# Maxima over the partitions of the samples' scores: from GpSimd's all-reduce to TensorE (turn, spread) and VectorE

## The chip, the cores and the metric

The kernel runs on one core of one Trainium2 chip. The metric is the device time of one execution in microseconds (us). The times are a median of three executions; the profile is one more execution, recorded with the hardware profiler. The engines are named as the profile names them: PE is TensorE, DVE is VectorE, ACT is ScalarE, POOL is GpSimd, SP is SyncE (here it only issues DMAs).

## The reference, cut to what matters

Two layers are applied to a prompt of 256 tokens and to 8 samples that each decode one token with a past of 2048. Each layer is a half-weighted SwiGLU, a token mixer with four head groups (A to D), and a second SwiGLU. The change touches group A (latent attention) and group B (windowed attention) of the samples, where a softmax needs the largest score of each head over all keys:

```python
# group A, one sample: lat_all is the paged cache and the new row, kn its keys, 4 heads
s = (jnp.einsum('nqhd,nkhd->nhqk', qn, kn) + jnp.einsum('nqhr,nkr->nhqk', qr, kr)).astype(jnp.float32) * MLA_SCALE
p = jax.nn.softmax(s, axis=-1).astype(lat.dtype)
ctx = jnp.einsum('nhqk,nkc->nqhc', p, lat)
# group B, one sample: three strided windows of 129 keys each
s = jnp.einsum('qhd,qjhd->hqj', q, kg).astype(jnp.float32) * B_SCALE
p = jax.nn.softmax(s, axis=-1).astype(v.dtype)
```

Groups C (mLSTM) and D (HGRN2) update a matrix state for every sample; their elementwise products are done by POOL beside the attention of the samples.

## The kernel before, in words

All data is 32-bit. Per layer the program runs a SwiGLU, the projections and the prompt's mixers, then the stage of the samples (`latent_samples` on PE and on DVE, and the loop over `b` on ACT), and a second SwiGLU. Every engine has its own hand-written list of instructions, and semaphores that count up tie them together; there is no scheduler. An engine carries out its list in order, so an instruction that waits holds all that stand behind it.

In the stage of the samples the loop `b` goes over the 8 samples and `g` over a sample's 16 pages of 128 keys, four pages to a step `c`. For each page PE turns the latent page (L1741), ACT copies it, PE multiplies it by the key weights and the absorbed query (L2140), ACT squares the key part of a pair of pages and copies the scores (L1004, L1007), and DVE sums the squares (`page_sums`, L1475). The keys lie on the 128 partitions, the pages and heads along the row. The later steps of a sample are spread over the next ones, so that in sample `b` these run too:

- DVE at `g == 2`: `latent_shift(b-2)` (L1461 to L1465) subtracts the maximum of sample b-2, then `latent_scores(b-1)` finishes the scores of sample b-1 (L1449, L1452) and takes their maximum along the row (L1454, semaphore `latent_max`). L1452 also gives the semaphore `kr_taken`, which PE awaits at `c == 2` of the same sample before it turns the rotary keys.
- POOL: `partition_all_reduce` (L635) takes the maximum of `lmx[:, 0, :]` over the 128 partitions and writes it to all of them (`latent_max_all`), which `latent_shift` awaits. The same is done once for the windows of group B (L646, `wmx`, `window_max_all`).
- ACT at `c == 1`: the exponentials of sample b-2 (`exps`); DVE at `g == 6` their sum; PE at `c == 3`: `values(b-2)` (L2027); DVE at `g == 12` `take_values(b-2)`; PE at `c == 0` of the next sample `value_sum` (L2036, L2037).
- DVE from sample 3 on: the products of the windows' keys with the query (`window_keys`, L1630) and their sums (`window_scores`), by a fixed table two in samples 3, 5 and 6 and one in samples 4 and 7; in sample 7 at `g == 8` the windows' maximum along the row (`window_max`, L1641).

POOL's list in this stage is: the last gathers of latent pages, then the eight reductions in order of the samples; behind the third stand the state products of group D (`state_d_decay`, `state_d_products`, L493 to L503), behind the fifth those of group C (`state_c_decay`, `state_c_products`, L511 to L527), behind the seventh the reduction for the windows. Group D's products await `state_m`, which DVE gives at the end of sample 2; DVE sums them at the end of sample 4 (L1521) and those of group C at the end of sample 6.

Behind the last sample come, on PE, `value_sum(5)`, `state_sums`, and then eight tiles of the output projection (`out_tile`, L2193) with the rest of the samples' work between them.

## Time and profile before

| | |
|---|---|
| three timed executions | 1741.20, 1742.39 (median), 1743.86 us |
| span of the profiled execution | 1744.7 us |
| PE busy | 1633.6 us, 94% of the span |
| DVE, ACT, POOL busy | 759.5 us (44%), 327.8 us (19%), 216.5 us (12%) |
| mean granted clock of PE | 0.973 of full |
| chain that ended last | PE 78%, "issue" 7%, DVE, POOL and ACT 3% each |
| reductions on POOL | L635 x16, 6.8 us busy, 136.7 us idle before them; L646 x2, 0.9 us |

The profile gives the span of its execution, from the first to the last instruction, and no other time of it; it is 2.3 us above the median of the timed ones. PE is nearly always busy, so what matters is where it is not. "Idle before" is the time an engine stood still ahead of an instruction; where the profile finds no event that ended it, it writes "issue". The stage of the samples lies at 458 to 636 us of the span in the first layer and at 1320 to 1500 us in the second.

### The profile page before, as it was taken

The page shows a single profiled execution, that of the slowest core. Times are in us where ns is not written, and L with a number is a line of the kernel's source. Part 1 is how long each engine was busy: PE and PEld are TensorE (multiplying, and loading weights), DVE is VectorE, ACT ScalarE, POOL GpSimd, SP SyncE. Part 2 cuts the span into 40 slices and gives each one's busy share as a digit, 9 for nine tenths or more (in the row PEclk, how much of TensorE's full clock was granted, in tenths as well). Part 3 has the DMA queues.
Part 4 walks back from the last instruction along what each step waited for, and adds up shares of the span by engine and source line. Part 5 has one row for each costly group of instructions (what it writes and reads, how often), then busy time and mean ns, then how long its engine had stood idle before and what let it go on. Part 6 is the DMA issues. An engine that isn't in the chain of part 4 may idle for free.

```text
span 1744.7 us, 25840 instructions
## 1 busy us (share of the span) xinstructions
PE 1633.6 (94%) x9098; PEld 1324.5 (76%) x9098; DVE 759.5 (44%) x1408; ACT 327.8 (19%) x852; POOL 216.5 (12%) x283
## 2 busy tenths in 40 slices
PE   6999999999878899999979999999998779999998
PEld 5888885768756778888868888766686567788887
DVE  4444213756547734442134441138564576444411
ACT  1000001434544300000000000023346442000000
POOL 2000000331405300000000000002314152000000
PEclk9999999999889999999989999999998999999999
DMA  8877452311533458785468766332217233787652
GB/s 285 290 260 238 133 154 97 120 55 55 176 95 105 157 169 295 258 272 134 132 203 280 240 212 163 123 131 86 79 33 237 71 109 121 240 284 240 211 159 66
DMA packets 234794, 295.18 MB, mean 169 GB/s; under 512 B 10216, under 2 KB 215320, under 8 KB 230968
## 3 DMA queue, kind: packets, MB, share of 16 engines
q1 hardware_dynamic: 224480, 196.32, 37.1%
q0 software_dynamic: 8608, 95.79, 15.7%
q10 hardware_dynamic: 1592, 1.61, 0.3%
q8 instruction: 64, 1.05, 0.2%
q14 instruction: 50, 0.41, 0.1%
HBM read 287.43 MB, written 73.33 MB: 207 GB/s over the span
## 4 chain that ended last, share of the span: by engine, by line
PE 78%; issue 7%; DVE 3%; POOL 3%; ACT 3%; DVEq 2%; POOLq 2%; DMA 1%; ACTq 1%
PE bank L1771 36%; PE bank L1788 18%; PE bank L1811 7%; PE bank L2193 3%; PE bank L2140 2%; PE bank L1817 2%; PE bank L1965 2%; PE bank L1741 2%; PE bank L1807 1%; POOLq L498 1%; PE bank L2027 1%; POOLq L632 1%; DMA cst<-in_constants 1%; ACT TM L1004 1%; POOL ring L469 0%
## 5 line engine op out<-in xcount | busy, mean ns | idle before, releaser
L1771 PE MATMUL bank<-h_T,ring 128*128 128x264 f32 x2816 | 633.9, 389 | 18.5 <-DVE h_T L1101 18.5
L1771 PEld LDWEIGHTS bank<-h_T,ring 128*128 128x128 f32 x2816 | 539.8, 192 | 113.0 <-DVE h_T L1101 20.5
L1788 PE MATMUL bank<-act_T,ring 128*128 128x264 f32 x1408 | 313.9, 386 | 0.0
L1788 PEld LDWEIGHTS bank<-act_T,ring 128*128 128x128 f32 x1408 | 267.9, 190 | 45.4
L1108 DVE TENSOR_SCALAR sg<-sg 128x264 f32<-128x264 f32 x88 | 26.2, 298 | 347.9 <-ACT sg L710 347.9
L1110 DVE RECIPROCAL sg<-sg 128x264 f32<-128x264 f32 x88 | 158.7, 1803 | 6.5
L1811 PE MATMUL bank<-ring,h_T 128*128 128x256 f32 (+2 forms) x512 | 154.4, 457 | 3.2 <-DVE h_T L1101 3.2
L710 ACT ACTIVATE sg<-bank 128x264 f32<-128x264 f32 x88 | 34.3, 390 | 614.4 <-PE bank L1771 614.4
L2140 PE MATMUL bank<-wuk,TM 128*128 128x288 f32 x512 | 148.8, 438 | 0.0
L1811 PEld LDWEIGHTS bank<-ring,h_T 128*128 128x128 f32 x512 | 97.2, 194 | 50.7 <-issue 37.8
L1121 DVE SCALAR_TENSOR_TENSOR x_T<-bank,x_T 128x264 f32<-128x264 f32 x32 | 13.9, 433 | 259.3 <-PE bank L1788 259.3
L2140 PEld LDWEIGHTS bank<-wuk,TM 128*128 128x128 f32 x512 | 99.2, 204 | 26.9 <-issue 2.7
L1475 DVE TENSOR_REDUCE decs<-TM 128x8 f32<-128x512 f32 x128 | 86.9, 683 | 61.3 <-ACT TM L1004 60.8
L1004 ACT ACTIVATE TM<-bank 128x512 f32<-128x512 f32 x128 | 76.5, 598 | 86.8 <-PE bank L2140 75.5
L481 POOL DMA_DIRECT2D out_s_swa_k<-in_cache_swa_k x16 | 8.0, 498 | 652.3 <-DVE act_T L1114 652.3
L1817 PE MATMUL bank<-h_T,ring 128*128 128x264 f32 x256 | 58.6, 389 | 0.0
L2193 PE MATMUL bank<-o_T,ring 128*128 128x256 f32 x256 | 58.2, 383 | 0.0
L1817 PEld LDWEIGHTS bank<-h_T,ring 128*128 128x128 f32 x256 | 48.2, 190 | 9.0 <-issue 1.1
L2193 PEld LDWEIGHTS bank<-o_T,ring 128*128 128x128 f32 x256 | 47.7, 190 | 7.2 <-issue 1.3
L689 ACT ACTIVATE rstd<-bank,eps 128x264 f32<-128x264 f32 x6 | 2.9, 480 | 243.6 <-PE bank L1758 239.1
L1741 PE MATMUL bank<-cst,ring 128*128 128x128 f32 x208 | 33.1, 286 | 15.6 <-DVE decs L1452 15.6
L1741 PEld LDWEIGHTS bank<-cst,ring 128*128 128x128 f32 x208 | 25.1, 148 | 27.7 <-DVE decs L1452 17.0
(412 smaller groups left out, 1460.1 us busy)
## 6 DMA issues: line engine op xcount, KB each, us to landing
ring<-in_w_gate SPq DMA_DIRECT2D x44, 1024.0 KB, 7.7
ring<-in_w_up SPq DMA_DIRECT2D x44, 1024.0 KB, 10.0
ring<-in_w_down SPq DMA_DIRECT2D x64, 704.0 KB, 6.3
out_s_swa_k<-in_cache_swa_k POOLq DMA_DIRECT2D x16, 2047.0 KB, 9.6
out_s_swa_v<-in_cache_swa_v POOLq DMA_DIRECT2D x16, 2047.0 KB, 14.9
ring<-in_w_in SPq DMA_DIRECT2D x16, 1024.0 KB, 6.6
ring<-in_w_in SPq DMA_DIRECT2D x16, 512.0 KB, 4.5
ring<-in_w_out SPq DMA_DIRECT2D x8, 1024.0 KB, 7.7
```

The costliest lines, as they stand in the source:

```text
L710: act.activation(sg[:, q, :], bank(2 * q, P, NT), ACT.Exp, scale=-1.0).then_inc(sem("gate_exp"), 1)
L1004: act.activation(SQ[:, g % 4:g % 4 + 2, :], page_pairs[g // 2 % 2][:, :, 0:GW], ACT.Square)\
L1110: dve.reciprocal(sg[:, q, :], sg[:, q, :])
L1475: dve.tensor_reduce(ssq[:, b % 2, g * H:g * H + 2 * H], SQ[:, g % 4:g % 4 + 2, :].rearrange("p k (h d) -> p (k h) d", h=H), AX.X, ADD).the ...
L1741: return pe.transpose(out, src, ident[0:rows, 0:rows])
L1771: last = pe.matmul(bank(2 * q + g, P, NT), w[:, g, c, q * P:(q + 1) * P], h_T[:, c, :], start=(c == 0), stop=(c == KC - 1))
L1788: last = pe.matmul(bank(4 + m % 2, P, NT), w[:, c, :], act_T[:, c, :], start=(c == 0), stop=(c == FT - 1))
L1811: last = pe.matmul(tile[0:ROWS[i], 0:cols], h_T[:, c, i * P:i * P + ROWS[i]], W[:, c, 0:cols], start=(c == 0), stop=(c == KC - 1))
L1817: last = pe.matmul(tile[:, 0:NT], W[:, c, i * P:(i + 1) * P], h_T[:, c, :], start=(c == 0), stop=(c == KC - 1))
L1965: last = pe.matmul(bank(bk, P, 2, 2, P)[:, h % 2, b, :], KP[:, h, b * P:(b + 1) * P], QP[:, h, b * P:(b + 1) * P], start=True, stop=True)
L2140: pe.matmul(bank(4 + g % 4, P, GW + DEC * H), latT[:, g, :], wuk[:, :], start=True, stop=True)\
L2193: last = pe.matmul(bank(m % 2, P, SEQ), w[:, c, m % 4 * P:(m % 4 + 1) * P], o_T[:, c, 0:SEQ], start=(c == 0), stop=(c == KC - 1))
```

## The change

The 18 reductions leave POOL. In their place, per sample, PE turns the row maxima (128 partitions by 4 heads) into 4 rows of 128 (`turn_tops`), ACT copies them out of PSUM, DVE takes the maximum along each row and multiplies it into a 4 by 4 diagonal (`latent_top`), PE spreads the diagonal over 128 partitions with a product by ones (`spread_top`), and ACT copies that to the place where `latent_shift` reads it. PE turns at `g == 8` of the next sample, DVE reduces at `g == 10`, PE spreads at `g == 0` of the sample after that. For the last sample, and for the windows (`turn_window_tops`, `window_top`, `spread_window_tops`), the steps stand behind the loop or in sample 7, and DVE reads PSUM itself in some of them. Three semaphores take the place of two: `tops_turned`, `top_ready`, `top_spread`, each counted 9 times per layer. POOL runs the state products right behind its gathers.

```diff
+        def nth_top(l, b):
+            return l * (DEC + 1) + (b + 1 if b < DEC - 1 else DEC + 1)
+        def window_nth(l):
+            return l * (DEC + 1) + DEC
```

POOL's list:

```diff
-                for b in range(DEC):
-                    pool.drain()
-                    pool.wait_ge(sem("latent_max"), l * DEC + b + 1)
-                    settled(pool)
-                    pool.partition_all_reduce(lmx[:, 1, :], lmx[:, 0, :], P, RMAX).then_inc(sem("latent_max_all"), 1)
-                    if b == 2:
-                        state_d_decay(l)
-                        state_d_products(l)
-                    if b == 4:
-                        state_c_decay(l)
-                        state_c_products(l)
-                    if b == 6:
...
+                state_d_decay(l)
+                state_d_products(l)
+                state_c_decay(l)
+                state_c_products(l)
```

ACT, between the square of a pair of pages and the copy of its scores:

```diff
+                            if b > 1 and g == 0:
+                                act.copy(lmx[:, 1, :], spread_tops).then_inc(sem("top_spread"), 1)
+                            if b and g == 8:
+                                act.copy(tops, turned_tops).then_inc(sem("tops_turned"), 1)
+                            if b == DEC - 1 and g == 12:
+                                act.copy(window_tops, turned_window).then_inc(sem("tops_turned"), 1)
```

DVE:

```diff
+            def latent_top(l, b):
+                dve.wait_ge(sem("tops_turned"), nth_top(l, b))
+                top = lmx[0:H, 2, 0:1]
+                dve.tensor_reduce(top, tops if b < DEC - 1 else turned_tops, AX.X, MAX)
+                dve.drain()
+                dve.tensor_scalar(lmx[0:H, 1, :], ident[0:H, 0:H], top, None, MUL).then_inc(sem("top_ready"), 1)
             def latent_shift(l, b):
-                dve.wait_ge(sem("latent_max_all"), l * DEC + (b + 1))
+                dve.wait_ge(sem("top_spread"), nth_top(l, b))
-                dve.tensor_tensor(lmx[:, 2, :], lmx[:, 1, :], new, MAX)
+                dve.tensor_tensor(lmx[:, 2, :], lmx[:, 1, :] if b < DEC - 2 else spread_tops, new, MAX)
...
+                        if g == 10 and b:
+                            latent_top(l, b - 1)
+                        if g == 14 and b == DEC - 1:
+                            window_top(l)
...
                 latent_shift(l, DEC - 2)
                 latent_scores(l, DEC - 1)
                 window_shift(l)
+                latent_top(l, DEC - 1)
...
             def window_shift(l):
-                dve.wait_ge(sem("window_max_all"), l + 1)
-                dve.tensor_tensor(wmx[:, 2, :], wmx[:, 2, :], wmx[:, 1, :], MAX)
+                dve.wait_ge(sem("top_spread"), window_nth(l))
+                dve.tensor_tensor(wmx[:, 2, :], spread_window, wmx[:, 1, :], MAX)
```

PE, its new functions and where they stand:

```diff
+            def turn_tops(l, b):
+                pe.wait_ge(sem("latent_max"), l * DEC + (b + 1))
+                return turn(turned_tops, lmx[:, 0, :], P)
+            def spread_top(l, b):
+                pe.wait_ge(sem("top_ready"), nth_top(l, b))
+                return pe.matmul(spread_tops, ones[0:H, 0:P], lmx[0:H, 1, :], start=True, stop=True)
...
+                            if b > 1 and g == 0:
+                                spread_top(l, b - 2)
+                            if b and g == 8:
+                                turn_tops(l, b - 1)
+                            if b == DEC - 1 and g == 12:
+                                turn_window_tops(l)
...
+                pe.wait_ge(sem("page_taken"), (l + 1) * (DEC * PAGES))
+                spread_top(l, DEC - 2).then_inc(sem("top_spread"), 1)
+                spread_window_tops(l)
                 value_sum(l, DEC - 3)
                 state_sums(l)
+                turn_tops(l, DEC - 1).then_inc(sem("tops_turned"), 1)
                 out_tile(l, 0)
+                spread_top(l, DEC - 1).then_inc(sem("top_spread"), 1)
                 values(l, DEC - 2)
```

`window_top` and `spread_window_tops` are as `latent_top` and `spread_top`, with 32 rows in place of 4.

POOL's list before, from the last gather to the state products of group D. `TM<-in_cache_mla_krope` is the last gather, `lmx<-lmx` a reduction, `act_T<-jq,U` the first product.

```order
L465 DMA U<-in_cache_mla_latent,pidx 128x2048 x2
L469 DMA TM<-in_cache_mla_krope,pidx 128x512
L633 ISA
L635 ISA [waits latent_max]
L635 ISA lmx<-lmx 128x4
L633 ISA
L635 ISA lmx<-lmx 128x4 [waits latent_max]
L633 ISA
L635 ISA lmx<-lmx 128x4 [waits latent_max]
L491 REGISTER_ALU
L493 ISA
L493 TENSOR_TENSOR act_T<-jq,U 128x512 [waits state_m]
```

The same place now (the lines are those of the changed kernel).

```order
L480 DMA U<-in_cache_mla_latent,pidx 128x2048 x2
L484 DMA TM<-in_cache_mla_krope,pidx 128x512
L506 REGISTER_ALU
L508 TENSOR_TENSOR act_T<-jq,U 128x512 [waits state_m]
L509 TENSOR_TENSOR act_T<-act_T,jq 128x512
```

The three reductions are gone from ahead of the products, and with them one more instruction without operands ahead of the first reduction (L635) and one ahead of the first product (L493); the products now wait for `state_m` alone.

PE's list before, behind the last page of sample 7: `value_sum(5)` (`cst,TM` and `mxs,ones`), `state_sums` (`red,cst`) and the first output tile (`o_T,ring`).

```order
L2036 MATMUL bank<-cst,TM 128x4 [waits values_taken]
L2037 MATMUL bank<-mxs,ones 128x4
L2057 ISA
L2058 REGISTER_ALU [waits page_taken]
L2059 MATMUL bank<-red,cst 32x129 [waits states_summed]
L318 ISA
L2190 ISA [waits slot_loaded_2]
L2193 MATMUL bank<-o_T,ring 128x256 [waits stream_added]
```

The same place now; `lmx,ones` and `wmx,ones` are the spreads, `cst,lmx` is the turn of sample 7.

```order
L2129 MATMUL bank<-lmx,ones 128x4 [waits top_ready]
L2138 ISA
L2139 MATMUL bank<-wmx,ones 128x32 [waits top_ready]
L2064 ISA
L2065 ISA [waits ctx_done]
L2066 MATMUL bank<-cst,TM 128x4 [waits values_taken]
L2067 MATMUL bank<-mxs,ones 128x4
L2087 REGISTER_ALU
L2088 MATMUL bank<-red,cst 32x129 [waits states_summed]
L2123 ISA
L1771 MATMUL bank<-cst,lmx 4x128 [waits latent_max]
L333 ISA
```

Two spreads now stand ahead of `value_sum(5)`, and the turn of sample 7, with its wait for `latent_max`, stands ahead of the first output tile, which follows behind the last row shown.

## Rows read from the trace of the kernel before

**Rows 1.** Waits of PE, 495 to 636 us: total, times, longest, us

```profile
PE bank L1741 <- DVE decs L1452: 16.5, 5, 9.1
```

**Rows 2.** The same, second layer, 1360 to 1500 us

```profile
PE bank L1741 <- DVE decs L1452: 17.3, 5, 8.8
```

**Rows 3.** Timeline of DVE: start, us, then the instruction; idle before it in brackets

```profile
501.09 0.16 DVE L1461 TENSOR_TENSOR lmx<-lmx,nsA 128x4 f32<-128x4 f32 x1 [10.96 <-POOL lmx L635]
...
530.46 0.68 DVE L1461 TENSOR_TENSOR lmx<-lmx,nsA 128x4 f32<-128x4 f32 x1
...
534.35 0.22 DVE L1452 TENSOR_TENSOR decs<-decs,bank 128x64 f32<-128x64 f32 x1 [0.15 <-issue]
...
539.05 1.98 DVE L1630 TENSOR_TENSOR h_T<-h_T,U 128x768 f32<-128x768 f32 x1
...
544.97 3.69 DVE L1521 TENSOR_REDUCE red<-act_T 128x64 f32<-128x2048 f32 x1 [0.91 <-POOL act_T L503]
...
551.58 0.16 DVE L1461 TENSOR_TENSOR lmx<-lmx,nsA 128x4 f32<-128x4 f32 x1 [1.74 <-POOL lmx L635]
...
589.05 0.27 DVE L1641 TENSOR_REDUCE wmx<-SB 128x32 f32<-128x96 f32 x1
...
594.02 0.27 DVE L1454 TENSOR_REDUCE lmx<-decs 128x4 f32<-128x64 f32 x1
```

**Rows 4.** Timeline of POOL, first layer

```profile
500.67 0.39 POOL L635 PARTITION_ALL_REDUCE lmx<-lmx  x1 [26.29 <-issue]
...
527.07 1.03 POOL L493 TENSOR_TENSOR act_T<-jq,U 128x512 f32<-128x512 f32 x1 [7.78 <-issue]
...
540.36 4.57 POOL L503 TENSOR_TENSOR act_T<-act_T,jq 128x512 f32<-128x512 f32 x4
...
551.16 0.39 POOL L635 PARTITION_ALL_REDUCE lmx<-lmx  x1 [6.22 <-issue]
...
561.07 1.01 POOL L511 TENSOR_SCALAR jq<-jq,sst 128x16 f32<-128x16 f32 x1 [7.50 <-issue]
...
570.51 1.90 POOL L527 TENSOR_TENSOR act_T<-act_T,jq 128x1024 f32<-128x1024 f32 x1
```

**Rows 5.** Timeline of PE, first layer, samples 2 to 7 and after

```profile
492.46 0.66 PE L1741 MATMUL bank<-cst,ring 128*128 128x128 f32 x4
...
502.19 1.12 PE L1741 MATMUL bank<-cst,sg 128*128 128x128 f32 x4 [9.07 <-DVE decs L1452]
...
503.10 4.05 PE L2140 MATMUL bank<-wuk,TM 128*128 128x288 f32 x8
...
513.65 2.19 PE L2140 MATMUL bank<-wuk,TM 128*128 128x288 f32 x8
...
526.78 2.19 PE L2140 MATMUL bank<-wuk,TM 128*128 128x288 f32 x8
...
543.99 2.19 PE L2140 MATMUL bank<-wuk,TM 128*128 128x288 f32 x8
...
553.59 3.31 PE L2140 MATMUL bank<-wuk,TM 128*128 128x288 f32 x8
...
562.66 2.19 PE L2140 MATMUL bank<-wuk,TM 128*128 128x288 f32 x8
...
578.72 2.19 PE L2140 MATMUL bank<-wuk,TM 128*128 128x288 f32 x8
...
587.47 1.06 PE L2027 MATMUL bank<-ring,decs 128*4 128x128 f32 x32 [0.92 <-DVE mxs L1469]
...
591.52 0.39 PE L2036 MATMUL bank<-cst,TM 128*128 128x4 f32 x2
...
591.76 0.36 PE L2037 MATMUL bank<-mxs,ones 128*128 128x4 f32 x2
...
592.39 3.72 PE L2193 MATMUL bank<-o_T,ring 128*128 128x256 f32 x16
```

**Rows 6.** Busy time by stretch; PEclk, DMA share and GB/s stand last

```profile
502.00:514.00 12.00, 10.84 (x74) 8.49 (x75) 5.15 (x14) 5.18 (x13) 0.37 (x1) 0.74 0.01 2
```

More of the change, by code:

```diff
@@ L95 @@
 OUT_CREDIT = 3
-RMAX = bass.bass_isa.ReduceOp.max
 def tickets():
@@ L290, in bank @@
             return cut(ps[i], 0, *shape)[0:rows]
+        MAX_AT = 384
+        turned_tops = ps[4][0:H, MAX_AT:MAX_AT + P]
+        turned_window = ps[4][0:DEC * H, MAX_AT:MAX_AT + P]
+        spread_tops = ps[4][:, MAX_AT:MAX_AT + H]
+        spread_window = ps[6][:, MAX_AT:MAX_AT + DEC * H]
+        tops = TM[0:H, 0, TMW - P:TMW]
+        window_tops = TM[0:DEC * H, 0, TMW - 2 * P:TMW - P]
+        def nth_top(l, b):
+            return l * (DEC + 1) + (b + 1 if b < DEC - 1 else DEC + 1)
+        def window_nth(l):
+            return l * (DEC + 1) + DEC
         ident = cst[:, K_ID:K_ID + P]
@@ L629, in _ @@
                 gather_rotary(DEC - 1)
-                for b in range(DEC):
-                    pool.drain()
-                    pool.wait_ge(sem("latent_max"), l * DEC + b + 1)
-                    settled(pool)
-                    pool.partition_all_reduce(lmx[:, 1, :], lmx[:, 0, :], P, RMAX).then_inc(sem("latent_max_all"), 1)
-                    if b == 2:
-                        state_d_decay(l)
-                        state_d_products(l)
-                    if b == 4:
-                        state_c_decay(l)
-                        state_c_products(l)
-                    if b == 6:
-                        pool.drain()
-                        pool.wait_ge(sem("window_max"), l + 1)
-                        settled(pool)
-                        pool.partition_all_reduce(wmx[:, 2, :], wmx[:, 0, :], P, RMAX)\
-                            .then_inc(sem("window_max_all"), 1)
+                state_d_decay(l)
+                state_d_products(l)
+                state_c_decay(l)
+                state_c_products(l)
                 pool.wait_ge(sem("states_updated"), l + 1)
@@ L1641, in window_max, with window_top @@
                 dve.tensor_reduce(w(0), over_keys, AX.X, MAX).then_inc(sem("window_max"), 1)
+            def window_top(l):
+                top = wmx[0:DEC * H, 5, 0:1]
+                dve.wait_ge(sem("tops_turned"), window_nth(l))
+                dve.tensor_reduce(top, window_tops, AX.X, MAX)
+                dve.drain()
+                dve.tensor_scalar(wmx[0:DEC * H, 2, :], ident[0:DEC * H, 0:DEC * H], top, None, MUL)\
+                    .then_inc(sem("top_ready"), 1)
             def window_shift(l):
                 dve.memset(ps[7], 0.0).then_inc(sem("window_cleared"), 1)
-                dve.wait_ge(sem("window_max_all"), l + 1)
-                dve.tensor_tensor(wmx[:, 2, :], wmx[:, 2, :], wmx[:, 1, :], MAX)
+                dve.wait_ge(sem("top_spread"), window_nth(l))
+                dve.tensor_tensor(wmx[:, 2, :], spread_window, wmx[:, 1, :], MAX)
                 dve.drain()
@@ L2056, in state_sums @@
             def state_sums(l):
-                pe.wait_ge(sem("page_taken"), (l + 1) * (DEC * PAGES))
                 pe.wait_ge(sem("states_summed"), l + 1)
@@ L2090, in turn_window, with turn_window_tops, spread_window_tops @@
                 last.then_inc(sem("window_turned"), 1)
+            def turn_tops(l, b):
[4 more added lines that the diff above has]
+                return pe.matmul(spread_tops, ones[0:H, 0:P], lmx[0:H, 1, :], start=True, stop=True)
+            def turn_window_tops(l):
+                pe.wait_ge(sem("window_max"), l + 1)
+                turn(turned_window, wmx[:, 0, :], P)
+            def spread_window_tops(l):
+                pe.wait_ge(sem("top_ready"), window_nth(l))
+                pe.matmul(spread_window, ones[0:DEC * H, 0:P], wmx[0:DEC * H, 2, :], start=True, stop=True)\
+                    .then_inc(sem("top_spread"), 1)
             def latent_samples(l):
```

## The prediction

> **What bounds the kernel now.** I read the page's busy line first, then the chain that ended last, then, for the stage of the samples alone, the waits of PE, and last the timelines of DVE, POOL and PE side by side. PE is busy almost all the time, and the chain runs through it, so only the places count where PE stands still. In the first layer's stage one group of waits stands out: PE waits 16.5 us in 5 pieces for L1452 on DVE, the longest 9.1 us [rows 1]; in the second layer it is 17.3 us in 5 pieces, the longest 8.8 us [rows 2]. The layers are alike, so I work out the first and count it twice.
>
> Why is DVE late with L1452? In its list L1452 stands behind L1461, the first step of the shift, and that one stood idle for 10.96 us in sample 2 and 1.74 us in sample 5 until POOL's reduction ended [rows 3]. POOL's timeline shows that the reduction is not what takes long: it lasts 0.39 us, but ahead of it POOL is idle with "issue" for 26.29 us the first time (behind the gathers) and 6.22 us behind the products of group D; a product behind a reduction has 7.78 us (group D) or 7.50 us (group C) ahead of it [rows 4]. So each change between the two kinds of instruction costs POOL 6 to 8 us, the first one more, and DVE and PE wait for it in two places.
>
> There is a second thing to see in DVE's timeline. While POOL runs its products, L1461 takes 0.68 us instead of 0.16, and a key product L1630 takes 1.98 us; L1452, which reads one operand from PSUM, stays at 0.22 [rows 3]. The products themselves hold DVE up, and the change does not remove them; it starts them earlier.
>
> **The change part by part** (us per layer; minus is a gain; a sample's length is the distance between the starts of its first page products on PE).
>
> 1. The reduction of sample 0 goes, and with it the wait in sample 2. PE gets back 9.07, the idle time ahead of the rotary turn [rows 5]. PE had stood still so long that the granted clock in the 12 us behind it is 0.74 of full [rows 6], that is, part of them ran at 1.2 and not at 2.4 GHz: the turn took 1.12 instead of 0.66 and the page products of a step 4.05 instead of 2.19 [rows 5], 0.46 and 1.86 more. Together -11.4. Bounds: -9.1 if PE slows down all the same, -12.4 if the catching up of ACT and DVE behind the gap gains another microsecond.
>
> 2. Group D's products move one sample earlier. They await `state_m`, which DVE gives at the end of sample 2; before, three reductions and 7.78 us of issue lay between, so that they ran from 527.07 to 544.93 (540.36 and 4.57) [rows 4], beside sample 4. Now they start with sample 3. Sample 3 was 13.13 long (513.65 to 526.78) and sample 4 17.21 (526.78 to 543.99) [rows 5]. I take what sample 4 bore and put it on sample 3, and since sample 3 has two key products and not one, a second held one, 1.98 [rows 3], in full. Sample 3: 19.19; sample 4: 13.13. Net +2.0. Bounds: 0 if the second key product finds room, +6.1 if sample 4 becomes no shorter because the products run on into it.
>
> 3. In sample 5 DVE waited 0.91 for the end of group D's products, ahead of their sum L1521 (3.69, which stays), and 1.74 for the reduction [rows 3]. Both go: -2.65. The page products behind it took 3.31 and not 2.19 [rows 5]: -1.1. Group C's products (561.07 to 572.41, 11.3 [rows 4]) lose their 7.50 of issue and move from beside sample 6 to beside sample 5. Sample 6 was 16.06 long (562.66 to 578.72) [rows 5], 2.93 more than sample 3; I move that to sample 5, net 0. Together -3.8. Bounds: -6.7 if sample 5 hides it behind what it waits for anyway, -0.9 if sample 6 does not become shorter.
>
> 4. The new instructions in the loop. PE: a spread is two small records like L2036, whose next follows 0.24 later (591.52 to 591.76) [rows 5]; the turn of 4 columns I take at half of that, 0.12. DVE: a reduction like L1641, 0.27, and a small operation like L1461, 0.16 [rows 3]: 0.43. ACT has two small copies more per sample, which lie in the time in which it waits for PE. Where PE sets the length (samples 2, 4, 6, 7) I count 0.36, where DVE does (samples 3, 5) 0.43: +2.3. Bounds: 0 if they fall into the waits that remain, +4.7 if both count in all six.
>  The new waits: PE's turn at `g == 8` waits for `latent_max`, with the page products of half a sample queued behind it, and ACT and DVE waiting for those. DVE gives `latent_max` with L1454, the instruction right behind L1452, and PE has waited for L1452 already and turned four blocks since (0.66 [rows 5]); so I take no wait. PE's spread at `g == 0` waits for `top_ready` from DVE's `g == 10`, and PE's `value_sum` just ahead of it has waited for DVE's `g == 12`: no wait. DVE's `latent_top` waits for an ACT copy that stands ahead of the squares of pages 10 and 11, which DVE has just reduced: no wait.
>
> 5. Behind the loop. PE started the first output tile at 592.39 [rows 5], while DVE's last L1454 ends at 594.29 (594.02 and 0.27) [rows 3]. Now the turn of sample 7 stands between and waits for it, with all output tiles queued behind: +1.9. `window_top` on DVE ahead of it: +0.43, by item 4. In sample 7 the turn of the windows' maxima waits for L1641, which ends at 589.32 [rows 3], while PE is done with its values at 588.53 (587.47 and 1.06) [rows 5]: +0.79. Two turns and the last spread are +0.48; the first two spreads fall into the wait for sample 7. Together +3.6. Bounds: +0.5 (only the instructions) and +5.
>
> Costed at nothing: POOL's stores of the new states leave earlier, beside the loading of an output weight slab and of the last keys. They are hidden as long as the keys of sample 6 land before their product; if not, some of the high end of item 3 is used.
>
> Sum: -11.4 + 2.0 - 3.8 + 2.3 + 3.6 = -7.3 per layer, -14.6 in both. The profiled span of 1744.7 becomes 1730.1; it lies 2.3 over the median of the timed runs, 1742.4, so I predict 1728 us. The low ends (-11.4, 0, -6.7, 0, +0.5) give -17.6 per layer, 1707; the high ones (-9.1, +6.1, -0.9, +4.7, +3.6) +4.4, 1751.
>
> **The rivals.**
>
> A. Every wait for L1452 goes. Then the gain is 16.5 and 17.3 [rows 1, 2] and 3.4 of slow clock in each layer (0.46, 1.86, 1.12 by items 1 and 3), less items 4 and 5 (5.9 per layer): -40.6 + 11.8 = -28.8, 1714 us. For it: POOL's issue time is behind the two longest waits. Against it: the wait in sample 4 ended while DVE ran held-up instructions, with no reduction awaited, and the products stay.
>
> B. No change. The products of groups D and C hold DVE in the samples that they move to and those they leave gain nothing, as DVE trails PE by too much: item 2 is +6.1 and item 3 -0.9, in sum -11.4 + 6.1 - 0.9 + 2.3 + 3.6 = -0.3 per layer, 1742 us. For it: samples 3 and 5 are those with two key products. Against it: sample 3 was back at 13.13 right behind the worst wait.
>
> C. Slower. The turn at `g == 8` stops PE in every sample as item 5 has it behind the loop, since DVE's maximum comes 1.9 later than PE could go on. Six samples by 1.9 are +11.4, with the rest -7.3 + 11.4 = +4.1 per layer, 1751 us; it becomes slower from 1.2 per sample on. For it: PE's waits show that DVE is never far ahead of it. Against it: L1452, for which PE waits already, is next to L1454, while behind the loop PE waited for neither.
>
> On this the Trainium skill, page "GPSIMD Engine Reference", section "Engine selection", puts a reduction along the partition dimension on GpSimd, so by that rule C would be what to expect; the trace has 0.39 us for the reduction, but 26.29, 6.22, 7.78 and 7.50 us around it [rows 4]. The same page, section "Instruction dispatch", says that the first call to a freshly loaded kernel of POOL pays a load of about 6 us with no instruction in the profile; the last three gaps agree with it, and the first, behind the gathers, is longer.
>
> That the change doesn't do what it says is C's or B's case: POOL is taken out of the ring, but PE, ACT and DVE hand over in its place.
>
> **How the numbers follow.** Forecast 0.70 (its own range 1718 to 1737), A 0.18, B 0.07, C 0.05. A measurement of this kernel can tell about 0.2% (3.5 us) from no change. Forecast and A are faster: 0.88; B is the same: 0.07; C is slower: 0.05. The range is 1709 to 1739: it holds the forecast and A's 1714 and leaves out B, C and the lowest ends.
>
> **What would show it.** In the profile after: no idle POOL time of 6 us or more ahead of the products, which start as soon as DVE gives `state_m`; no wait of PE over 3 us in sample 2, and the clock at full there; sample 3 the longest, near 19 us, with the long L1461-like instructions in it, and sample 4 near 13; PE idle for some 2 us ahead of the first output tile. The prediction is wrong if sample 3 stays near 13 (then A) or if PE's new turns show waits of their own (then C).

## The result, and the profile after

| | before | after |
|---|---|---|
| median of 20 executions each | 1745.42 us | 1737.76 us |
| ratio after to before, 95% interval | | 0.9963 [0.9951, 0.9974] |
| span of the profiled execution | 1744.7 us | 1734.9 us |
| mean granted clock of PE | 0.973 | 0.974 |

By the ratio the change makes the kernel 6.5 us faster (4.5 to 8.6). Forecast were 14.6, in a range of 1709 to 1739 us: the direction is as forecast and the time inside the range (though just outside the forecast's own 1718 to 1737), but less than half of the forecast gain is there.

First the part that went. The view of PE's waits in the first layer's stage; its columns are what was waited for, us in total, times, the longest one:

```profile
PE bank L2066 <- DVE TM L1451: 5.4, 3, 2.5
PE bank L1771 <- DVE decs L1460: 1.9, 2, 1.4
...
PE bank L2057 <- DVE mxs L1485: 1.5, 2, 1.2
...
PE bank L1771 <- DVE wmx L1662: 0.9, 1, 0.9
PE bank L2139 <- DVE wmx L1670: 0.8, 1, 0.8
```

The wait for the scores (L1452 before, L1460 now) fell from 16.5 us [rows 1] to 1.9. In its place stands a wait that was small before (1.3 us in 3 pieces), PE's value sum (L2066) for DVE's copy of a sample's values (L1451, `take_values`): 5.4 us.

POOL's timeline of the same stage; columns are start, duration, the instruction, in brackets the idle time ahead of it and what ended it:

```profile
506.66 1.04 POOL L508 TENSOR_TENSOR act_T<-jq,U 128x512 f32<-128x512 f32 x1 [30.54 <-DVE sst L1538]
...
543.11 0.27 POOL L526 TENSOR_SCALAR jq<-jq,sst 128x16 f32<-128x16 f32 x1 [17.79 <-ACT sst L989]
```

Both groups of products now start when their data come, not 7.78 and 7.50 us of issue after a reduction [rows 4]; this is as forecast.

Now the place where the gain was lost. DVE at the end of sample 3:

```profile
515.07 1.94 DVE L1651 TENSOR_TENSOR h_T<-h_T,U 128x768 f32<-128x768 f32 x1
...
518.56 0.27 DVE L1469 TENSOR_REDUCE lmx<-TM 4x1 f32<-4x128 f32 x1
518.91 0.48 DVE L1471 TENSOR_SCALAR lmx<-cst,lmx 4x4 f32<-4x4 f32 x1
...
519.91 1.50 DVE L1651 TENSOR_TENSOR h_T<-h_T,U 128x768 f32<-128x768 f32 x1
521.33 0.28 DVE L1451 COPY TM<-bank 128x128 f32<-128x128 f32 x1
```

Ahead of the copy stand two key products (L1651), which take 1.94 and 1.50 us beside POOL's products (0.95 in sample 4, where none runs), and between them the two new instructions (L1469, L1471). And PE, which waits for the copy at the start of sample 4:

```profile
521.66 0.39 PE L2066 MATMUL bank<-cst,TM 128*128 128x4 f32 x2 [2.49 <-DVE TM L1451]
...
522.51 3.04 PE L2196 MATMUL bank<-wuk,TM 128*128 128x288 f32 x8
525.34 1.06 PE L1771 MATMUL bank<-cst,ring 128*128 128x128 f32 x4
526.20 2.58 PE L2196 MATMUL bank<-wuk,TM 128*128 128x288 f32 x8
```

Behind the wait the page products of two steps take 3.04 and 2.58 us (2.21 and 2.11 in the same places of sample 5) and four turns 1.06 instead of 0.60. The table by stretches (PE busy, PEld, DVE, ACT, POOL, then the granted clock) says why:

```profile
512.00:520.00 8.00, 7.03 (x65) 5.44 (x64) 7.68 (x16) 4.38 (x12) 7.84 (x7) 1.00 0.03 6
520.00:528.00 8.00, 6.34 (x24) 4.99 (x25) 5.17 (x11) 2.35 (x8) 5.16 (x5) 0.79 0.64 201
528.00:536.00 8.00, 8.00 (x74) 6.48 (x73) 6.70 (x18) 5.56 (x17) 0.00 (x0) 1.00 0.30 93
```

In the middle stretch the granted clock is 0.79: a part ran at 1.2 and not at 2.4 GHz. So the wait costs its 2.49 us and 1.8 more behind it. At the start of sample 6 it looks the same (2.35 us).

Last the end of the stage, PE ahead of the first output tile:

```profile
582.99 0.38 PE L2129 MATMUL bank<-lmx,ones 4*128 4x4 f32 x2 [0.18 <-ACT decs L1015]
584.14 0.40 PE L2139 MATMUL bank<-wmx,ones 32*128 32x32 f32 x2 [0.77 <-DVE wmx L1670]
...
585.45 0.37 PE L1771 MATMUL bank<-cst,lmx 128*4 128x128 f32 x1
585.64 5.16 PE L2254 MATMUL bank<-o_T,ring 128*128 128x256 f32 x16
```

PE waits for the windows' maximum (0.77), then the turn of sample 7 (585.45) waits for nothing, and the first output tile takes 5.16 us instead of 3.72 [rows 5]. The granted clock is low there too:

```profile
584.00:592.00 8.00, 7.86 (x59) 6.09 (x59) 3.46 (x21) 0.81 (x4) 0.00 (x0) 0.79 0.67 254
```

For the comparisons below I use one cut that can be made in every profile: the distance between the starts of the rotary scores of neighbouring samples on PE's timeline (L2111 before, L2161 after), then from sample 7's to the first output tile, and from there to the second FFN. Column s4 runs from the rotary scores of sample 3 to those of sample 4, so the wait at the start of sample 4 lies in it. The prediction cuts at the first page products, which puts the same wait into sample 3; the lengths by the two cuts are not to be compared. First layer of each profile, us:

| kernel | s2 | s3 | s4 | s5 | s6 | s7 | to tile | to FFN | sample 0 to FFN |
|---|---|---|---|---|---|---|---|---|---|
| before | 27.99 | 12.42 | 17.89 | 17.99 | 16.06 | 14.14 | 1.89 | 43.59 | 166.37 |
| before, second profile | 26.73 | 12.42 | 17.46 | 18.73 | 16.06 | 14.13 | 1.90 | 43.58 | 165.41 |
| after | 16.96 | 14.93 | 17.37 | 14.01 | 17.23 | 15.52 | 3.78 | 44.91 | 159.22 |
| after, second profile | 18.52 | 14.93 | 18.97 | 14.01 | 17.23 | 15.51 | 3.79 | 44.96 | 162.43 |
| no_maxima | 16.34 | 14.92 | 14.75 | 13.83 | 16.75 | 14.33 | 2.10 | 43.59 | 151.01 |
| no_maxima_take_first | 16.34 | 14.92 | 14.56 | 13.84 | 13.56 | 14.33 | 2.10 | 43.59 | 147.64 |
| take_first | 18.64 | 14.93 | 15.95 | 14.00 | 13.48 | 15.52 | 4.30 | 45.90 | 157.23 |
| take_first_out | 18.65 | 14.93 | 15.94 | 14.01 | 13.47 | 15.52 | 2.32 | 44.08 | 153.43 |
| filler | 18.65 | 14.93 | 15.70 | 14.01 | 15.56 | 15.52 | 3.79 | 45.14 | 157.81 |
| no_products | 20.21 | 13.06 | 13.74 | 13.63 | 13.74 | 20.32 | 3.78 | 45.14 | 158.13 |
| no_window_maxima | 16.95 | 14.93 | 17.37 | 14.00 | 17.23 | 14.57 | 3.69 | 45.14 | 158.39 |

Over the four layers of two profiles each, the last column is 166.4 before and 160.0 after: 6.4 us per layer gained, 12.7 in both. By the first pair of profiles alone it is 14.9, by the second 10.5.

### The profile page after: what moved, and what is told of

It reads as the page before. It is cut to its first block, busy times and chain, and to the rows that moved or that the text cites. A ratio compares the mean times of both kernels' runs of the same rounds, so it can differ in the third digit from the quotient of the medians.

```text
span 1734.9 us, 25992 instructions
## 1 busy us (share of the span) xinstructions
PE 1643.8 (95%) x9152; PEld 1331.9 (77%) x9152; DVE 762.0 (44%) x1444; ACT 330.6 (19%) x880; POOL 211.1 (12%) x265
## 3 DMA queue, kind: packets, MB, share of 16 engines
q8 instruction: 64, 1.05, 0.3%
## 4 chain that ended last, share of the span: by engine, by line
PE 85%; DVE 4%; DVEq 3%; issue 3%; ACT 3%; DMA 1%; ACTq 1%
PE bank L1801 37%; PE bank L1818 18%; PE bank L1841 7%; PE bank L2196 5%; PE bank L2254 3%; PE bank L1771 3%; PE bank L1847 2%; PE bank L1995 2%; PE bank L1837 1%; DVEq L1655 1%; DMA cst<-in_constants 1%; PE bank L2057 1%; PE bank L2075 0%; DVE decs L1491 0%; PE bank L1945 0%
## 5 line engine op out<-in xcount | busy, mean ns | idle before, releaser
L1801 PE MATMUL bank<-h_T,ring 128*128 128x264 f32 x2816 | 637.3, 390 | 19.4 <-DVE h_T L1109 19.4
L1122 DVE TENSOR_TENSOR act_T<-sg,bank 128x264 f32 x88 | 37.8, 429 | 16.5 <-issue 16.5
```

The costliest lines, as they stand in the source:

```text
L1122: dve.tensor_tensor(act_T[:, bass.ds(j * 2 + q, 1), :].rearrange("p a t -> p (a t)"), sg[:, q, :], bank(2 * q + 1, P, NT), MUL).then_inc(s ...
L1801: last = pe.matmul(bank(2 * q + g, P, NT), w[:, g, c, q * P:(q + 1) * P], h_T[:, c, :], start=(c == 0), stop=(c == KC - 1))
```

## The experiments

All ratios are to the kernel before, with the 95% interval; 0.001 is 1.7 us. My theory was that the gain was lost to the price of the new instructions: to their place in DVE's list and to the clock behind the waits. Against it stood a loss outside the stage, a first profile of before that was longer than usual, and POOL's products.

**The two kernels again.** No edit.

> The kernel before, unchanged, for a second profile. In the first pair of profiles the stretch from the twelve turns (342 us) to the second FFN of the layer became 6.98 us shorter in the first layer and 7.71 in the second, -14.7 as forecast, and 4.9 us were lost outside it (1.5 at the start, 2.9 in the last gate/up run, 0.5 between). Theory 1 (the loss outside belongs to the change: PE comes to the FFN with less rest and is granted a lower clock): the four gate/up runs of 704 matmuls sum again to about 634 us here, and the two stretches again to about 591 us (340.79 to 635.98, and 1203.92 to 1499.94). Theory 2 (the first profile of before was a long one): the stretches sum to 8 us less here, because PE's wait for L1452 in sample 2 is under 6 us and not 9, and the gate/up runs differ from 634 by 2 or 3 us by chance.

> The kernel after, unchanged, for a second profile and a second ratio. Theory 1: the gate/up runs sum again to 637 us, 3 over before's, the two stretches to about 576.5 us, and the ratio is 0.996. Theory 2: the stretches are again at 576 us within 1.5 (no reload of POOL's is left in them that could vary), the gate/up runs lie on either side of before's, and the ratio lies between 0.994 and 0.997 with the session.

Measured: before 1.0011 [0.9995, 1.0028], after 0.9965 [0.9950, 0.9980]. The stage of before is much the same in its second profile; that of after is 3.2 us longer in the first layer, in samples 2 and 4 (table). Theory 2's main sign, a wait under 6 us in sample 2 of before, did not come: it was 8.55. The four FFN runs of gate and up matmuls, summed, one row from each of before's second and after's second profile (columns: group, busy us, mean ns, idle before):

```profile
L1771 PE MATMUL bank<-h_T,ring 128*128 128x264 f32 x2816 | 634.3, 389 | 18.6 <-DVE h_T L1101 18.6
```

```profile
L1801 PE MATMUL bank<-h_T,ring 128*128 128x264 f32 x2816 | 637.1, 390 | 19.0 <-DVE h_T L1109 19.0
```

So 3 us are lost in the FFNs in both pairs (633.9 and 637.3 in the first), as theory 1 has it. It does not follow that the change is the cause: in the other kernels with the change the sum lies between 632.6 and 637.0, and in before with one exchange in DVE's list (below) it is 637.8. What fits theory 2 is that before's stretch from the first FFN run to sample 0's rotary scores was 442.66 us once and 446.15 to 446.79 three times, and 446.16 to 446.55 in all four of after; that chance alone is 0.9 us per layer in the mean of the profiles. In the means of two profiles the span fell by 7.0: -12.7 in the two stages, +3.1 in the FFN runs, +0.9 ahead of the first one, +1.7 in those stretches. The profiles of all runs say more: the span less the two stages (the table's last column, both layers) is 1408.9, 1411.4 and 1415.9 us in the three without the change, in the mean 1412.0, and 1407.8 to 1416.4 in the eleven of after and of the kernels made from it, in the mean 1412.5. They show no loss outside the stage that goes with the change; that both profiles of after lie at the upper end (1415.3 and 1416.4) stays unexplained.

**The maxima left out** (no_maxima: after without items 4 and 5).

```diff
-                            if b and g == 8:
-                                turn_tops(l, b - 1)
...
-                dve.tensor_tensor(lmx[:, 2, :], lmx[:, 1, :] if b < DEC - 2 else spread_tops, new, MAX)
+                dve.tensor_tensor(lmx[:, 2, :], lmx[:, 0, :], new, MAX)
...
```

Each partition goes on with its own maximum; all turns, spreads, their copies on ACT and the small instructions on DVE are left out.

> Leaves out the maximum over the partitions altogether: each partition goes on with its own maximum, and TensorE's turns and spreads, the two ScalarE copies and the small VectorE instructions are gone; POOL works as in the kernel after. It is the kernel after without items 4 and 5 of the prediction. By those items (2.3 in the loop and 3.6 behind it per layer) it is 11.8 us faster than the kernel after, 1726 us or a ratio to before of 0.989. Rival: in the loop the new instructions cost nothing, as they fall into waits that remain, and only the 4.2 us per layer count that the end of sample 7 and the first output tile lost: 8.4 us, ratio 0.991. Second rival: nothing of it is on the path, what is late in the samples is DVE beside POOL's products: 0.996.

Measured: 0.9854 [0.9828, 0.9880], lower than all three expected. This run splits the sum. What the change removes and moves (items 1 to 3) is worth 0.0146, 25.5 us (21 to 30); forecast were 26.4 (13.2 per layer). What it adds (items 4 and 5) costs 0.9965 - 0.9854 = 0.0111, 19.4 us (about 14 to 25, from the two intervals); forecast were 11.8. In the table the same: 151.0 against 160.0, 9.0 per layer, and in the first layers of the first profiles 8.2, of it 2.6 in sample 4, 1.2 in sample 7, 0.6 and 0.5 in samples 2 and 6, 3.0 behind the loop. PE at the start of samples 4 and 6 in this kernel:

```profile
514.69 0.39 PE L2055 MATMUL bank<-cst,TM 128*128 128x4 f32 x2 [1.28 <-DVE TM L1445]
...
515.16 2.19 PE L2179 MATMUL bank<-wuk,TM 128*128 128x288 f32 x8
...
544.34 0.39 PE L2055 MATMUL bank<-cst,TM 128*128 128x4 f32 x2 [2.34 <-DVE TM L1445]
```

At sample 4 the wait for the copy is there too, but 1.28 instead of 2.49, and behind it the page products run at full clock. At sample 6 it is 2.34, as long as in the kernel after: that wait is not the doing of the new instructions.

**The copy of the values ahead of the key product** (take_first).

```diff
+                        if g == 12 and b > 1:
+                            take_values(l, b - 2)
                         if (b, g) in K_TURN:
                             window_keys(l, K_TURN[b, g])
...
-                        if g == 12 and b > 1:
-                            take_values(l, b - 2)
```

> The kernel after, with VectorE's copy of a sample's values ahead of the key product that is issued at the same page (page 12) and not behind it. In the kernel after, PE waits 2.49 us at the start of sample 4, 2.35 of sample 6 and 0.54 of sample 7 for that copy, and the page products behind the first two run at 3.04 and 3.55 us instead of 2.19. Theory 1 (the wait for L1452 came back as a wait for this copy, because two maxima instructions and a held key product of 1.5 to 2.5 us stand ahead of it; the order in VectorE's list is the price): the three waits and the slow clock behind them go, 5 to 8 us per layer, ratio to before about 0.989. Theory 2 (VectorE has too much work in samples 3 and 5 whatever its order): PE waits for its next delivery, L1460 in the sample behind, as long as it waited before; within 2 us of the kernel after, 0.995 to 0.997.

Measured: 0.9884 [0.9864, 0.9904], near theory 1: 14 us (about 10 to 18) better than the kernel after by an exchange of two neighbours. DVE and PE around sample 4's start:

```profile
519.67 0.27 DVE L1451 COPY TM<-bank 128x128 f32<-128x128 f32 x1
519.86 1.31 DVE L1651 TENSOR_TENSOR h_T<-h_T,U 128x768 f32<-128x768 f32 x1
```

```profile
519.99 0.39 PE L2066 MATMUL bank<-cst,TM 128*128 128x4 f32 x2 [1.05 <-DVE TM L1451]
...
520.84 3.90 PE L2196 MATMUL bank<-wuk,TM 128*128 128x288 f32 x8
```

Sample 6 falls from 17.23 to 13.48 and sample 4 from 17.37 to 15.95 (table), 5.2 per layer or 10.3 in both; the wait of 2.49 is 1.05, those ahead of samples 6 and 7 are gone. One part of theory 1 did not come: behind the wait of 1.05 the page products still take 3.90. In take_first_tail (below), with the same order here, a wait of 1.06 has full clock behind it and sample 4 is 14.66 long. So the length of the wait alone does not decide what the clock does.

**The same exchange in the kernel before** (b_take_first; the same diff).

> The kernel before with the same exchange as take_first. There PE waits only 1.7 us in four pieces per layer for the copy of the values. Theory 1: the wait for the copy is a product of the change, since in the kernel before the shift that waits for POOL stands ahead of it and PE has lost its time there; nothing to gain, ratio 0.999 to 1.001. Theory 2: the exchange is good by itself and has nothing to do with the change; 3 us per layer as in the kernel after, 0.996.

Measured: 0.9996 [0.9984, 1.0009], theory 1. Within 3 us the exchange is worth nothing as long as PE and DVE lose their time at the reductions; the long wait for the copy came with the change. (In its one profile the two stages are 4.1 us shorter than in before's mean, and the rest is longer.)

**The same exchange without the maxima** (no_maxima_take_first; both diffs).

> Leaves out the maximum over the partitions as no_maxima does, and has VectorE's copy of the values ahead of the key product as take_first does. The distance to take_first (0.9884) is the price of the turns, spreads and small instructions in the better order; in the order of the kernel after it was 0.9965 - 0.9854 = 0.0111, 19 us. Theory 1 (most of that price was the late copy of the values): the price falls to the 11.8 us of items 4 and 5, ratio 0.9816. Theory 2 (the price has nothing to do with that order): it stays 19 us, 0.977. Theory 3 (without the maxima the copy is not late at all): the exchange brings nothing here, 0.985, and the price is 6 us.

Measured: 0.9795 [0.9780, 0.9810], between theories 1 and 2. The exchange is worth 10 us here too, so most of the late copy is the doing of the two held key products and not of the maxima; the maxima make it 4 us worse (a price of 0.0089, 15.5 us, in this order against 19.4 in the other). The intervals alone do not tell these 4 us from nothing; the table does: the exchange shortens samples 4 and 6 by 5.2 per layer with the maxima and by 3.4 without.

**Work in the waits** (filler).

```diff
+                        if c == 0 and b in (4, 6):
+                            for i in range(16):
+                                turn(ps[2][:, 128 + i % 3 * P:128 + i % 3 * P + P], cst[:, K_ID:K_ID + P], P)
                         if c == 0 and b > 2:
                             value_sum(l, b - 3)
```

> The kernel after, with 16 turns of the identity into a free part of a bank (some 2 us of PE work whose output nobody reads) ahead of the value sum at the start of samples 4 and 6, that is, inside the waits of 2.49 and 2.35 us for the copy of the values. The waits stay, only PE is not idle in them. Theory 1 (half of what these waits cost is the lower granted clock behind them): the page products behind them take 2.11 to 2.21 again instead of 3.04 and 2.58 (sample 4) and 3.55 (sample 6), the turns 0.60 instead of 1.06, 1.8 us in each, 3.6 per layer, ratio 0.9965 - 0.0042 = 0.992. Theory 2 (the clock there does not hang on these waits): the slow page products stay, the ratio is 0.9965 or up to 0.001 higher.

Measured: 0.9909 [0.9894, 0.9924], theory 1: useless work makes the kernel after 9.8 us faster (about 6 to 13). PE at the start of sample 4, and the granted clock there:

```profile
519.07 1.91 PE L1771 MATMUL bank<-cst 128*128 128x128 f32 x16
521.74 0.39 PE L2066 MATMUL bank<-cst,TM 128*128 128x4 f32 x2 [0.76 <-DVE TM L1451]
...
522.59 2.21 PE L2199 MATMUL bank<-wuk,TM 128*128 128x288 f32 x8
```

```profile
520.00:528.00 8.00, 7.24 (x45) 6.01 (x44) 5.91 (x14) 3.54 (x13) 5.23 (x5) 1.00 0.75 230
```

The value sum starts as late as in the kernel after (521.74 and 521.66), but the page products take 2.21, not 3.04, and the clock is 1.00, not 0.79. Samples 4 and 6 are both 1.67 us shorter (table), 6.7 over the two layers; where the rest of the 9.8 lies is not shown.

**Without POOL's products** (no_products; one small copy stands for each group, so the states are not updated).

```diff
-                state_d_decay(l)
-                state_d_products(l)
...
+                pool.tensor_copy(OUTER[:, 0, 0:1], sst[:, 4:5]).then_inc(sem("state_d_products"), 1)
```

> The kernel after with POOL's state products left out (decay, update and reading of both states; one small copy stands for each, so that all waits stay). By items 2 and 3 of the prediction the products cost 6.06 us in sample 3 and 2.93 in sample 5 of a layer, 18 in all: ratio to before 0.986. Theory 1 (order): VectorE still has two key products of about 1 us ahead of the copy of the values, PE still waits about 1.3 us for it at the start of samples 4 and 6, and the gain over the kernel after is 5 to 6 us per layer, 0.990. Theory 2 (the products hold VectorE and that is all): no wait for the copy is left, samples 3 to 6 are 13 to 14 us long, and the gain is 9 us per layer or more.

Measured: 0.9898 [0.9880, 0.9915], the ratio of theory 1 with the sample lengths of theory 2; waits of 0.54 for the copy are left at samples 4 and 6. Samples 3 to 6 are 13.06 to 13.74 us long, 9.4 shorter together than in the kernel after. Items 2 and 3 gave the products 9.0, but that the two numbers meet is partly luck: the 9.4 hold the late copy and the clock behind it, for which those items had no term, and take_first gets 5.2 of them back with the products in place. Sample 7 takes half of it back, for another reason. DVE, then PE:

```profile
562.53 0.96 DVE L1656 TENSOR_TENSOR h_T<-h_T,U 128x768 f32<-128x768 f32 x1 [2.03 <-DMA h_T<-in_cache_swa_k]
```

```profile
563.75 0.39 PE L2071 MATMUL bank<-cst,TM 128*128 128x4 f32 x2 [2.67 <-DVE TM L1456]
...
564.92 4.21 PE L2201 MATMUL bank<-wuk,TM 128*128 128x288 f32 x8
```

The key product of sample 6 waits for its keys, the copy of the values stands behind it, PE waits 2.67 for that, and the clock falls again. A copy that stands behind something slow is the same fault with another cause.

**The end of the stage: four kernels.** tail_later puts the turn of sample 7 behind the first output tile, its spread behind the values of sample 6, and DVE's last maximum behind the windows' sum:

```diff
-                turn_tops(l, DEC - 1).then_inc(sem("tops_turned"), 1)
                 out_tile(l, 0)
+                turn_tops(l, DEC - 1).then_inc(sem("tops_turned"), 1)
...
```

> The kernel after with the turn of sample 7's maxima behind the first output tile and not ahead of it, its spread behind the values of sample 6, and DVE's last maximum behind the windows' sum. By item 5 the wait of 1.9 us for DVE's maximum and the slower first output tile behind it (5.16 instead of 3.72) go: 3.3 us per layer, 6.7 in both, ratio to before 0.9925. Rival: the wait only moves, since the values of sample 6 wait for DVE and ACT anyway, or the spread then stops PE by a microsecond ahead of the second output tile: within 2 us of the kernel after, 0.995 to 0.997.

Measured: 0.9972 [0.9957, 0.9987], the rival. The windows' spread still waits, and the tile behind it is no faster than in the kernel after:

```profile
585.24 0.40 PE L2139 MATMUL bank<-wmx,ones 32*128 32x32 f32 x2 [0.77 <-DVE wmx L1670]
...
587.09 6.31 PE L2254 MATMUL bank<-o_T,ring 128*128 128x256 f32 x16
```

no_window_maxima leaves the windows' maximum over the partitions out and keeps that of the samples:

```diff
-                spread_window_tops(l)
...
```

> The kernel after, in which only the maximum of the windows' scores over the partitions is left out (its turn, its ScalarE copy, two VectorE instructions, its spread); that of the samples' scores stays. Theory 1 (behind the loop it is the windows' part that PE waits for, 0.85 for L1662 and 0.77 for L1670, and not the turn of sample 7): these, the 0.68 of PE's two instructions and the slow first output tile (5.16 instead of 3.72) go, 3.7 us per layer, ratio 0.992. Theory 2 (item 5 as predicted: sample 7's turn waits for L1462): PE waits 0.8 or more at that turn instead, the gain is under 1.5 per layer, 0.995 to 0.9965.

Measured: 0.9950 [0.9934, 0.9965], theory 2. Sample 7 is 0.95 shorter, but now PE waits for the other maximum:

```profile
583.35 0.27 PE L1767 MATMUL bank<-cst,lmx 128*4 128x128 f32 x1 [1.10 <-DVE lmx L1460]
```

take_first_tail is take_first with the windows' spread moved behind the state sums:

```diff
-                spread_window_tops(l)
                 value_sum(l, DEC - 3)
                 state_sums(l)
+                spread_window_tops(l)
```

> As take_first, and the spread of the windows' maxima stands behind the last value sum and the state sums of PE and not ahead of them. In the kernel after PE waits 0.77 us for VectorE ahead of that spread, and the first output tile behind it takes 5.16 to 5.22 instead of 3.72. If the wait alone counts, 0.8 per layer less than take_first, ratio 0.001 lower; if with it the clock in the first output tile stays at full, 2.2 per layer less, 0.0025 lower; if the three waits ahead of it (1.16, 0.85, 0.18 us) already set the clock, no difference that can be measured.

Measured: 0.9895 [0.9879, 0.9912], no difference from take_first: as in the run before, the turn of sample 7 waits instead (0.86). The two waits hide each other, and to take one away is not enough. take_first_out, take_first again, therefore puts the first tile ahead of both, and has DVE and ACT finish sample 6 before the windows:

```diff
-                spread_window_tops(l)
                 value_sum(l, DEC - 3)
                 state_sums(l)
-                turn_tops(l, DEC - 1).then_inc(sem("tops_turned"), 1)
                 out_tile(l, 0)
+                spread_window_tops(l)
+                turn_tops(l, DEC - 1).then_inc(sem("tops_turned"), 1)
...
```

> take_first, with the first output tile ahead of the windows' spread and of sample 7's turn on PE; VectorE and ScalarE finish sample 6 (its sum and exponentials) ahead of the windows' shift and exponentials, so that PE's values of sample 6 need not wait for the windows. Theory 1: PE no longer waits 0.77 ahead of the first output tile, and 0.6 of small instructions move behind it, where they are still PE time; with the clock at full in that tile 2.2 us per layer less than take_first, ratio 0.986. Theory 2 (VectorE is as late as before and PE waits for it behind the tile instead, or the clock is set by the earlier waits of 1.16 and 0.85 us): no difference, 0.988 to 0.9895.

Measured: 0.9846 [0.9830, 0.9862], theory 1: 6.6 us (about 2 to 11) better than take_first, 21 better than the kernel after and 27 better than the one before, the fastest of those that compute everything. From sample 7's rotary scores to the second FFN it is 3.8 and 2.3 us shorter than take_first in the two layers. PE:

```profile
575.31 0.38 PE L2129 MATMUL bank<-lmx,ones 4*128 4x4 f32 x2 [0.18 <-ACT decs L1015]
...
576.15 0.41 PE L2088 MATMUL bank<-red,cst 128*32 128x129 f32 x2
576.49 3.72 PE L2254 MATMUL bank<-o_T,ring 128*128 128x256 f32 x16
580.14 0.40 PE L2139 MATMUL bank<-wmx,ones 32*128 32x32 f32 x2
```

No wait but 0.18 stands ahead of the tile, which is back at 3.72, and the spread behind it finds its data. Against no_maxima_take_first the maxima cost 0.9846 - 0.9795 = 0.0051 in this order, 8.9 us (about 5 to 13); the 11.8 of items 4 and 5 lie inside that interval. The kernel without the maxima was not run in this order, so what the order is worth by itself is not shown.

## Why the prediction missed

By the prediction's own cut, from first page products to first page products, the samples are these (us; means of four layers before and after, of two for no_maxima; the forecast is the first layer's):

| | s2 | s3 | s4 | s5 | s6 |
|---|---|---|---|---|---|
| before | 26.7 | 13.1 | 17.2 | 19.4 | 15.8 |
| forecast by items 1 to 3 | 15.8 | 19.2 | 13.1 | 17.8 | 13.1 |
| no_maxima | 15.6 | 16.5 | 13.2 | 16.4 | 14.8 |
| after | 16.5 | 17.8 | 14.9 | 16.6 | 15.4 |

- **Items 1 to 3, what goes and moves: 26.4 forecast, 25.5 measured** (no_maxima, 21 to 30). That the sums meet does not make each term right. Item 1 is: sample 2 lost 11.1 in no_maxima (11.4 forecast). Item 2 has the direction, sample 3 longer and sample 4 as short as forecast, but sample 3 grew by 3.3 and not by 6.1, so it gained 0.7 where +2.0 was charged. Item 3 has its size, 4.0 for 3.8, but most of it lies in sample 5 and not in sample 6. In the two stages of no_maxima's profile 30.8 us are gone, more than both numbers; that profile is of the fastest of its six executions.
- **Item 4, the new instructions in the loop: this step failed.** It counted durations, 0.36 or 0.43 per sample, and for the new waits it took those that the new instructions themselves have. Of the value sum it said that PE "has waited for DVE's `g == 12`" and so nothing waits anew; it took that wait as given. But `latent_top` at `g == 10` stands in DVE's list ahead of that very copy, behind a held key product. In the loop the first layer lost 5.2 to the new instructions, where 3.1 were forecast (2.3, and the 0.79 that item 5 put into sample 7); half of it is in sample 4, where PE waits 2.49 and not 1.28 and the clock behind the wait is lower. The wait of 2.35 at sample 6 is there without the new instructions too; it came with the moved products, for whose late copy items 2 and 3 had no term. take_first and filler show the mechanism from two sides: the order makes the wait, and the lower clock behind it takes 1.7 us more.
- **Item 5, behind the loop: nearly right in size, wrong in its place.** In sample 7 PE waits 0.85 for L1662 (0.79 forecast), and behind the loop the table has 3.0 more than without the maxima (2.8 forecast). The 1.9 us of wait for `latent_max` were not seen at the turn, since PE had stood for the windows' maximum just before (0.77), and the rest is the slow first tile. tail_later, aimed at the place that the prediction named, gained nothing.
- **The two items together: 11.8 forecast, 19.4 measured** (18.0 in the stages of the profiles): 7.6 of the 8.1 us that are missing. By the experiments that is 8.9 of work in the best order tried, 3.9 from the order around the copy and 6.6 from the order ahead of the first tile, each known to some 4 us, and the last one with the reservation made at take_first_out.
- **The sum stopped at the stage's borders.** In the profiles of the two kernels 12.7 of the 14.6 are there, and 5.7 were given back outside, in FFN runs and in stretches that vary by themselves. In the mean of all profiles the time outside is the same with and without the change, so the cause of this part stays open.
- **Slips in the sum.** The ends of 1707 and 1751 us take items 1 and 5 at the forecast instead of at their bounds of -12.4 and +5; with those they are 1705 and 1754. The 2.3 us taken off between span and median did not hold: the profiled span after lies 2.9 us under the median, not over it. Neither decides anything here.
- **Rivals.** A's condition came true almost in full, 14.6 of 16.5 us of waits for the scores went, yet not its time: it had no term for what PE would wait for next. B and C did not come: the turn at `g == 8` shows no wait of its own in any sample.
- **The clock.** Items 1 and 3 charged the lower clock to the old waits only; behind the new waits of 2.3 to 2.5 us it is lower as well. The Trainium skill, page "TensorE: Matmul & The Clock Gate", section "HAM oscillation — how this bites in real kernels", describes a matmul kernel whose waits for DMA between bursts put the array back to the half clock again and again. This case agrees, with a wait for a copy: 0.79 behind 2.49 us of it, 1.00 with work in it.

## What to carry to other kernels

Price an inserted instruction by what stands behind it in its engine's list and who waits for that, not by its duration alone: here some 10 of 19 us went with the order. When a long wait goes, look for the delivery that is late next, and try to move it ahead of slow neighbours: two neighbours exchanged were worth 14 us, and nothing before the change. Where PE must wait in front of dense work, read the clock behind the wait, as it is part of its price (1.8 us behind 2.49 here); work that nobody reads can then be cheaper than idleness.

## What was unexpected of the hardware

The clock also fell where PE had not stood still just before. In sample 2 of the second profile of after, page products take 3.46 us with no idle time ahead of them, and the stretch has 0.79 with PE busy for all of its 8 us:

```profile
486.61 0.66 PE L1771 MATMUL bank<-cst,ring 128*128 128x128 f32 x4
487.20 0.38 PE L2129 MATMUL bank<-lmx,ones 4*128 4x4 f32 x2
487.51 3.46 PE L2196 MATMUL bank<-wuk,TM 128*128 128x288 f32 x8
```

```profile
484.00:492.00 8.00, 8.00 (x35) 5.46 (x34) 2.20 (x4) 4.04 (x12) 0.00 (x0) 0.79 1.05 274
```

In the first profile the same stretch had 1.00, so sample 2 is 16.95, some 18.6 or 20.2 us long in kernels that do the same there. The longer ones stand in 12 of the 18 layers profiled with the samples' spreads, and in none of the four without them (no_maxima and no_maxima_take_first, 16.34 each). So it may be a price of the spreads that item 4 had no term for; that they are the cause is not shown. What it hangs on stays open, as does the level of an FFN run behind the stage (156.9, 158.3 to 158.6 or 159.5 to 159.9 us).
